# First mixer of a two-layer encoder: attention in pairs of heads, placed between the half blocks of a reordered input projection and of an output projection that begins with the finished heads

**Profiler page.** One profiled execution on the slowest core, in us unless ns is written; L12 is line 12 of the kernel. 1 busy time (PEld: TensorE's weight loads), 2 busy tenths in 40 slices (PEclk: granted clock), 3 DMA queues, 4 the chain that ended last, 5 costly groups with the idle time before them and its releaser, 6 DMA issues.

```text
span 1519.2 us, 20854 instructions
## 1 busy us (share of the span) xinstructions
PE 1471.8 (97%) x7832; PEld 1248.3 (82%) x7832; DVE 1173.6 (77%) x994; ACT 979.4 (64%) x904; POOL 21.2 (1%) x41
## 2 busy tenths in 40 slices
PE   6999999999998899999999999999999999999997
PEld 6976899998986688888888888888888888888885
DVE  6476545445675688888888888889888888888887
ACT  5345433443753477777777777777777777777775
POOL 1000000000001000000000000000000000000000
PEclk9999999999999899999999999999999999999999
DMA  9631455644354499899989989989999998998982
GB/s 318 244 112 32 162 189 188 194 144 139 119 173 158 146 378 380 322 352 386 368 314 377 376 311 379 371 311 377 374 325 348 385 372 307 372 382 307 371 324 95
DMA packets 198192, 428.42 MB, mean 282 GB/s; under 512 B 8805, under 2 KB 39041, under 8 KB 198146
## 3 DMA queue, kind: packets, MB, share of 16 engines
q1 hardware_dynamic: 198146, 427.79, 78.4%
HBM read 426.71 MB, written 1.05 MB: 282 GB/s over the span
## 4 chain that ended last, share of the span: by engine, by line
PE 90%; DVE 4%; ACT 3%; issue 2%; DMA 1%; POOL 0%; SPq 0%; DVEq 0%; POOLq 0%; ACTq 0%
PE ps L1307 27%; PE ps L1309 27%; PE ps L1308 27%; PE ps L1743 1%; DVE w_lo L1255 1%; PE ps L1712 1%; ACT w_hi L746 1%; PE ps L1408 1%; PE ps L1787 1%; PE ps L1382 1%; DMA raw<-mem_kv 1%; PE ps L1396 0%; PE ps L1419 0%; PE ps L1680 0%; PE ps L1627 0%
## 5 line engine op out<-in xcount | busy, mean ns | idle before, releaser
L1255 DVE TENSOR_TENSOR w_lo<-raw,w_hi 128x2048 fp32r<-128x2048 f32 (+1 forms) x224 | 442.5, 1985 | 61.6 <-ACT w_hi L746 61.0
L746 ACT ACTIVATE w_hi<-raw 128x2048 fp32r<-128x2048 f32 (+1 forms) x224 | 372.7, 1672 | 130.3 <-PE ps L1309 130.2
L1307 PE MATMUL ps<-w_hi,xt_hi 128*128 128x512 f32 (+2 forms) x1064 | 413.4, 389 | 2.6 <-DVE xt_lo L1142 1.5
L1309 PE MATMUL ps<-w_hi,xt_lo 128*128 128x512 f32 (+2 forms) x1064 | 407.0, 383 | 0.0
L1308 PE MATMUL ps<-w_lo,xt_hi 128*128 128x512 f32 (+2 forms) x1064 | 406.1, 382 | 0.0
L1255 DVE TENSOR_TENSOR w_lo<-arena,w_hi 128x2048 fp32r<-128x2048 f32 x144 | 295.6, 2053 | 29.6 <-ACT w_hi L746 29.0
L746 ACT ACTIVATE w_hi<-arena 128x2048 fp32r<-128x2048 f32 x144 | 248.7, 1727 | 82.4 <-PE ps L1309 82.1
L850 DVE TENSOR_TENSOR w_lo<-raw,w_hi 128x2048 fp32r<-128x2048 f32 (+2 forms) x69 | 149.8, 2172 | 162.9 <-ACT w_hi L515 162.9
L1307 PEld LDWEIGHTS ps<-w_hi,xt_hi 128*128 128x128 f32 x1064 | 200.1, 188 | 42.6 <-DVE w_lo L1255 3.6
L515 ACT ACTIVATE w_hi<-raw 128x2048 fp32r<-128x2048 f32 (+2 forms) x69 | 125.4, 1820 | 165.2 <-PE ps L1309 156.2
L1309 PEld LDWEIGHTS ps<-w_hi,xt_lo 128*128 128x128 f32 x1064 | 200.0, 188 | 38.2
(11 more groups left out here) (221 smaller groups left out, 1232.8 us busy)
## 6 DMA issues: line engine op xcount, KB each, us to landing
raw<-exp_gate SPq DMA_DIRECT2D x74, 1024.0 KB, 5.5
raw<-exp_up SPq DMA_DIRECT2D x48, 1024.0 KB, 5.7
arena<-exp_down SPq DMA_DIRECT2D x48, 1024.0 KB, 5.3
arena<-exp_up SPq DMA_DIRECT2D x40, 1024.0 KB, 7.0
raw<-exp_down SPq DMA_DIRECT2D x40, 1024.0 KB, 6.5
arena<-exp_gate SPq DMA_DIRECT2D x24, 1024.0 KB, 7.0
raw<-exp_up SPq DMA_DIRECT2D x32, 512.0 KB, 4.8
raw<-even_gate SPq DMA_DIRECT2D x11, 1024.0 KB, 5.4
```

Of the source, the lines that this page charges most:

```text
L746: ins = act.activation(w_hi[:, n % CUT, at:at + src.shape[1]], src, ACT.Copy)
L1255: ins = dve.tensor_tensor(w_lo[:, n % CUT, cols], src, w_hi[:, n % CUT, cols].bitcast(F32), ALU.subtract)
L1307: pe.matmul(dst, a[0], b[0], start=start, stop=False, skip_group_check=shared)
L1309: return pe.matmul(dst, a[1], b[0], start=False, stop=stop, skip_group_check=shared)
```

**Starting point.**

| what | us |
|---|---|
| median of 3 runs | 1519.97 (1519.82 to 1524.59) |
| the profiled execution's own time | 1521.01 |
| its span, first to last instruction | 1519.2 |
| TensorE busy in the span | 1471.8 |
| DVE busy | 1173.6 |
| ACT busy | 979.4 |

**Task.**

```python
u = rms_norm(h, even_norm1[j])
q, k, v, qm = jnp.split(u @ even_w_in[j], [768, 1536, 2304], axis=-1)    # even_w_in: 1024 x 2560
mix = neighbourhood_attention(q, k, v, even_rpb[j])      # 12 heads of 64, bias and column mask
mo = memory_attention(qm, mem_k, mem_v)                  # 4 heads of 64 over 256 memory rows
h = h + jnp.concatenate([mix, mo], axis=-1) @ even_w_out[j]              # even_w_out: 1024 x 1024
h = h + swiglu(rms_norm(h, even_norm2[j]), even_w_gate[j], even_w_up[j], even_w_down[j])
```

**Patch.** The input projection takes its blocks in the order 4, 1, 2, 0, 3 and has one place in PSUM (banks 0 and 1) for all of them. Attention works on pairs of heads in the order memory pairs 6 and 7, then 4, 5, 0, 1, 2, 3. A pair's four score matmuls stand side by side in two banks, its four output matmuls too, in one bank. There are two score buffers in SBUF in place of three, one bank for the turn and one for the output. The pieces of the pairs stand between the half blocks of the input projection and of the output projection. The scale 1/8 goes into the copies of q. The output projection takes the second half of the contraction first (pairs 4 to 7), for both column halves, and then the first half as pairs 0 to 3 become ready. The cuts in ACT's and DVE's queues, the adds and the mean squares are placed anew. The diff, cut to its core:

```diff
+IN0_BLOCKS = (4, 1, 2, 0, 3)
+OUT0_BLOCKS = ((0, 1), (1, 1), (0, 0), (1, 0))
+PAIRS0 = (6, 7, 4, 5, 0, 1, 2, 3)
...
@@ ACT
+            def exps(m):
+                for a in range(2):
+                    n = 2 * m + a
+                    act.wait_ge(scores_max, n + 1)
+                    if PAIRS0[m] >= 6 and m >= 1:
+                        act.wait_ge(probs_turned, n - 1)
+                    for t in range(TT):
+                        src = ps[:, 2 + a, T * t:T * (t + 1)] if PAIRS0[m] >= 6 else s_a[:, a, t, :]
+                        act.activation(s_a[:, a, t, :], src, ACT.Exp, bias=stat[:, n, t, 0:1],
+                                       accum_out=stat[:, n, t, 1:2]).then_inc(probs_exp, 1)
...
+            high_to(S_IN0 + CUT)
+            in0_copy(0)
+            high_to(S_IN0 + 1 + CUT)
+            exps(0)
+            high_to(S_IN0 + 2 + CUT)
+            in0_copy(1)
+            probs_high(0, 0)
+            probs_high(0, 1)
+            exps(1)
+            high_to(S_IN0 + 3 + CUT)
...
+            for m in (4, 5):
+                mixed_high(m)
+                probs_high(m + 1, 0)
+                probs_high(m + 1, 1)
+                exps(m + 2)
+                high_to(S_OUT0 + m - 4 + CUT)
+            mixed_high(6)
+            probs_high(7, 0)
+            probs_high(7, 1)
+            mixed_high(7)
             def norm_after_out(i, slot0, added):
                 for c in range(2):
-                    high_to(slot0 + 2 * c + 1 - c + CUT)
+                    if i == 4:
+                        high_to(slot0 + 2 * c + 1 - c + CUT)
+                    else:
+                        high_to(slot0 + 2 + c + CUT)
                     for t in range(TT):
                         act.wait_ge(out_added, added + 2 * c + t + 1)
                         mean_squares(i, h, [(t, c)])
@@ DVE
+            low_to(S_IN0 + 1 + CUT)
+            bias_copy(4, 6)
+            scores_shifted(0)
+            low_to(S_IN0 + 2 + CUT)
+            probs_scaled(0)
+            in0_copy(1)
+            bias_copy(6, 8)
+            scores_shifted(1)
+            low_to(S_IN0 + 3 + CUT)
+            probs_scaled(1)
+            bias_copy(8, BIAS_GROUPS)
+            mixed_low(0)
...
+            scores_shifted(5)
+            low_to(S_IN0 + 9 + CUT)
+            probs_scaled(5)
+            for m in (4, 5):
+                mixed_low(m)
+                scores_shifted(m + 2)
+                low_to(S_OUT0 + m - 4 + CUT)
+                probs_scaled(m + 2)
+            mixed_low(6)
+            mixed_low(7)
             dve.wait_ge(tables_in, 16)
-            add_out(S_OUT0, 0, 2)
+            for c in range(2):
+                low_to(S_OUT0 + 2 + c + CUT if c == 0 else S_OUT0 + 2 + CUT)
+                for t in range(TT):
+                    if t == 0:
+                        dve.wait_ge(out_bank, c + 1)
+                    else:
+                        dve.wait_ge(slot_done, S_OUT0 + 3 + c)
+                    hs = h[:, t, 512 * c:512 * (c + 1)]
+                    dve.tensor_tensor(hs, hs, out0_ps(c, t), ALU.add).then_inc(out_added, 1)
+            low_to(S_OUT0 + 3 + CUT)
             norm(2, h)
@@ PE
+            def scores(m):
+                if m >= 1 and PAIRS0[m - 1] >= 6:
+                    pe.wait_ge(probs_exp, 4 * m)
+                elif m >= 1:
+                    pe.wait_ge(scores_max, 2 * m)
+                for t in range(TT):
+                    for a in range(2):
+                        r, head = slice(HEAD * a, HEAD * (a + 1)), 2 * PAIRS0[m] + a
+                        ins = pe.matmul(ps[:, 2 + a, T * t:T * (t + 1)], q_of(head)[r, tok[t]], k_of(head)[r, :],
+                                        start=True, stop=True)
...
+            in0_block(1, 1)
+            bias_products(6, 8)
+            turn_probs(0, 0)
+            scores(1)
+            turn_probs(0, 1)
+            in0_block(2, 0)
+            turn_probs(1, 0)
+            bias_products(8, BIAS_GROUPS)
+            heads_out(0)
+            turn_probs(1, 1)
+            in0_block(2, 1)
+            heads_out(1)
+            in0_block(3, 0)
+            scores(2)
+            in0_block(3, 1)
+            turn_probs(2, 0)
+            scores(3)
+            turn_probs(2, 1)
+            in0_block(4, 0)
+            heads_out(2)
+            turn_probs(3, 0)
+            scores(4)
+            turn_probs(3, 1)
+            in0_block(4, 1)
...
+            pe.wait_ge(mix_lo, 4)
+            out0_products(0, range(4, 8))
+            heads_out(4)
+            turn_probs(5, 0)
+            scores(6)
+            turn_probs(5, 1)
+            out0_products(1, range(4, 8))
+            heads_out(5)
+            turn_probs(6, 0)
+            scores(7)
+            turn_probs(6, 1)
+            pe.wait_ge(mix_lo, 6)
+            out0_products(2, range(0, 2))
+            heads_out(6)
+            out0_products(3, range(0, 2))
+            turn_probs(7, 0)
+            pe.wait_ge(mix_lo, 7)
+            out0_products(2, range(2, 3))
+            turn_probs(7, 1)
+            out0_products(3, range(2, 3))
+            heads_out(7)
+            pe.wait_ge(mix_lo, 8)
+            out0_products(2, range(3, 4))
+            out0_products(3, range(3, 4))
-            project_out(S_OUT0, 2, [(mix_lo, 4), (mix_lo, 8)])
             turn(2)
```

More of the change, by code:

```diff
@@ L424, in _ @@
                 sp.dma_start(rp_a[q:q + RPB_C], rpb).then_inc(rpb_in, 16)
[L425 removed]
+            halves(S_IN0, even_in, 512 * IN0_BLOCKS[0], 512)
             sp.dma_start(cst[:, EARLY:], tables[:, EARLY:]).then_inc(tables_in, 16)
@@ L535, in turned_high @@
                                    ACT.Copy).then_inc(xt_hi_ready, 1)
[L537 to L557, removed]
@@ L571, in _, with in0_copy @@
                 act.activation(mkT[:, b, :], ps[:, 4 + b, 0:T], ACT.Copy).then_inc(kv_copied_a, 1)
[L573 to L581, removed]
+            def in0_copy(b):
+                act.wait_ge(slot_done, S_IN0 + 2 * b + 2)
+                c = IN0_BLOCKS[b]
+                src = ps[:, 0, :]
                 if c < 3:
@@ L879, in turned_low @@
                                       ALU.subtract).then_inc(xt_lo_ready, 1)
[L881 to L896, removed]
-                        settle()
[L898 to L912, removed]
@@ L964, in in0_copy @@
                 elif c == 3:
-                    dst = v0[:, 1, 0:512]
+                    dve.tensor_copy(v0[:, 1, 0:512], ps[:, 1, :]).then_inc(in0_copied_v, 1)
                 else:
[L967 to L989, removed]
@@ L1469, in _ @@
-                project(S_IN0 + 2 * c, gs, halves=range(1, 2), second=(1, 3))
-                if c < 2:
-                    bias_products(4 * c + 2, 4 * c + 4)
+                project(S_IN0 + 2 * b, gs, fresh=[(xt_lo_ready, 8)] * 2 if b == 0 else None,
+                        halves=range(half, half + 1), second=(1, 3))
+            in0_block(0, 0)
+            pe.wait_ge(kv_copied_v, 1)
+            pe.wait_ge(rp_parts, 7)
+            bias_products(0, 2)
+            in0_block(0, 1)
+            bias_products(2, 4)
@@ new lines, in _ @@
+            in0_block(1, 0)
+            bias_products(4, 6)
+            pe.wait_ge(kv_copied_a, 2)
+            scores(0)
+            in0_block(1, 1)
[11 more added lines that the diff above has]
+            in0_block(3, 0)
@@ new lines, in _, with out0_products @@
+            scores(2)
[9 more added lines that the diff above has]
+            in0_block(4, 1)
+            heads_out(3)
+            turn_probs(4, 0)
+            scores(5)
+            turn_probs(4, 1)
+            def out0_products(j, ks):
+                c, half = OUT0_BLOCKS[j]
+                w = slot(S_OUT0 + j, 4)
+                pe.wait_ge(lo_ready, S_OUT0 + j + 1)
+                for t in range(TT):
+                    for k in ks:
+                        a = part(xt, k, tok[t]) if k < 4 else part(hT, (k - 4) // 2, slice(T * (k % 2) + P * t, T * (k % 2) + P * (t + 1)))
+                        ins = mul3(out0_ps(c, t), a, part(w, k % 4), j < 2 and k == ks[0], k == 3)
+                    if k == 3 and t == 0:
+                        ins.then_inc(out_bank, 1)
+                if k in (3, 7):
+                    ins.then_inc(slot_done, 1)
```

236 lines of the change are left out of this document (147 added, 89 removed).

**Outcome.** The edit cost 0.79% of the run time.

The changed kernel takes 1533.48 us (median of 5 runs, 1527.67 to 1536.49) after 1519.97 (5 runs, 1518.82 to 1524.59): a ratio of 1.0079, with a 95% interval of 1.0051 to 1.0107. It is slower by 13.5 us between the medians, and by 12.0 by the ratio; forecast was 1532, in a range of 1523 to 1539. The profiled execution took 1536.49 around a span of 1534.7, the longest of the five, so its trace shows 15.5 us more than the profiled execution of before (1521.01).

The account below looks back on a forecast made before the run. The pairs' chain through ACT and DVE was taken to bound the mixer, using up TensorE's saving. The end's 8.2 plus the clock's 3.7 made 11.9: 1532.9 from the profiled 1521.01, 1532 against the median; range 1523 to 1539.

Parts of the forecast that it names:

- TensorE's pieces: Mixer attention: paired scores and outputs cost about one head's time each, 14.4 us less TensorE work.
- the fourth rival: Output products of a pair: the two heads don't overlap, 1.0 more for pairs 0, 1 and 7, 1535; chance 0.04.
- The third rival: Mixer, on the other side: cuts slip out of the pairs' chain, products end at 146, 1512; chance 0.15.
- The chain: Attention pairs: both cuts lie between scores and turn, 9.1 us from scores' end to turn, some 10.7 per pair.
- the walk: Mixer timeline from 31.9: idle 0.65 and 2.5 in the first two pairs, later 3.2, products end at 162.2.
- the clock's part: Mixer: lower TensorE clock after gaps of 2.5 and 3.2 us, 2.1 and 1.6, together 3.7 of 0 to 6.8.
- What was costed at nothing: Mixer: block order, loads, the 1/8 scale, single place for a block's products and early blocks' bias, no price.
- The end: Output projection's end: feed-forward cuts ahead of adds and squares delay the norm's turn to 172.1, 8.2 after 163.94.
- the second rival: Mixer: clock also falls in the four gaps of 1.5 to 1.9, 1.6 more each, 1538.5; chance 0.22.
- The first rival: Mixer: the clock holds in both larger gaps, leaving 8.2 alone, 1528; chance 0.22.
- The fifth: Attention: chain 0.7 shorter for six pairs by better overlap of heads, clock holds, 8.2 - 4.2, 1524; chance 0.07.

Follow-up runs that it names:

- the version with both parts: Changed kernel with scaling before low cuts, adds, squares and norm before feed-forward cuts, first feed-forward low cut between the last two pairs' low parts: 1507.81 us, ratio 0.9908.
- the run with fillers: Changed kernel with unused identity transposes on TensorE in the gaps before the first turn of pairs 2 to 7: 1530.00 us, ratio 1.0055.
- the end alone: Changed kernel with only the mixer's end rearranged, adds, squares and norm ahead of the feed-forward cuts: 1526.48 us, ratio 1.0036.

**Why the prediction was right, and where it was off.**

**TensorE's pieces.** Scores of a pair take 1.07 (88.77 to the next piece), outputs 1.02. That the outputs overlap fully speaks against the fourth rival. The saving of 14.4 us is borne out by the version with both parts, whose products end at 147.6. The forecast's own sum for that case was added up wrongly: 161.7 - 14.4 - 1.6 + 1.6 is 147.3, and not about 146. The third rival rests on that, and should have said 1513; the forecast itself doesn't use it.

**The chain.** Forecast were 9.1 us from the end of the scores to the turn and 10.7 per pair. Measured: 9.0 (scores(2) start at 88.77, end 1.07 later, turn at 98.84) and 10.65 (110.90 to 121.55 to 132.21, and 143.98 to 154.63) where the clock held. The forecast gaps were 1.5 to 1.9 and 3.2; measured 1.42 to 1.85 and 2.98, with 0.09 ahead of pair 3's turn, where slow products filled the gap. The early part of the walk was off: 0.18 and 1.88 us of idle time in place of 0.65 and 2.5 in the first two pairs, with 0.83 behind ACT's high part (75.51), which the walk didn't have. (For the first, the walk's own numbers, 55.0 and a chain of 9.1 less 1.6, give 62.5 and not 62.95; it started at 62.26.) The first bias products start 0.4 earlier than the walk has them (37.33 for 37.74), and in all scores(2) end at 89.8, not 90.3. The products end at 165.8; less the clock's part below, 4.2, that is 161.6 for a forecast of 162.2. What was costed at nothing stayed so in this kernel: of TensorE's waits in the loop none is for a block's copies, a bias or a load. With the low cut behind the scaling it didn't: there the wait for a block's copy is 0.82, near the 0.8 at which the forecast priced an uncovered copy.

**The end.** Forecast was a turn at 172.1 without the clock's part, 175.8 with its 3.7; measured 176.73. Of the difference 0.9 is POOL: the forecast let the norm start when the last low cut was done, 174.92 here, but it started at 175.83, since POOL's work came only behind that cut. That is the step that failed, by that much: the forecast let POOL's work run unhindered beside the low cut, done at its 171.0. The hole itself, from the last product to the turn, was forecast at 9.9 (162.2 to 172.1) and is 10.93.

**The clock.** Here the size was right and the places were not, so that the size fits is luck. Forecast: it falls behind the first gap of 2.5 and the second of 3.2, for 2.1 and 1.6. In the profiled execution it held behind the first (first row), and fell at 98, 132 and 156:

```profile
72.19 0.66 PE L1487 MATMUL ps<-cst,arena 128*128 128x128 f32 x4 [1.88 <-DVE arena L943]
...
99.89 2.08 PE L1473 MATMUL ps<-arena 64*128 64x256 f32 x8
...
132.97 2.08 PE L1473 MATMUL ps<-arena 64*128 64x256 f32 x8
...
157.82 1.06 PE L1487 MATMUL ps<-cst,arena 128*128 128x128 f32 x4
```

What these cost: the turns of pairs 2 and 3 lie 12.06 apart and those of pairs 5 and 6 11.77, over 10.65: 1.4 and 1.1. From the first late quarter to the last outputs it was 5.02 (155.69 to 160.71) after 3.39 in the version with both parts (139.13 to 142.52): 1.6. Together 4.2 for a forecast of 3.7, and just what the run with fillers has less in the same stretch. Behind the same gap of 1.86 to 1.88 at 72 us the clock held in three of the traces (the changed kernel, the end alone, the outputs head by head) and fell in three: with the doubled products, with fillers and with the last low cut moved it was 0.86, 0.72 and 0.57 from 72 to 84. These three ran on one chip, and two of those that held on another; whether that plays a part is not shown. Within the one profiled execution, too, a gap of 1.4 to 1.9 us sometimes brings the lower level and sometimes not: behind 1.85 and 1.62 it fell, behind 1.88, 1.58 and 1.42 it held. With the gap of 2.98 that makes three falls, where the forecast had two and the second rival six.

**From the mixer to the span.** The forecast took the 11.9 us as final. On the trace the feed-forward part starts 12.7 later, but runs at full clock (1.00 from 180.69 on, after 0.90 in the same 19 us of before), which gives back 1.9. A stretch at half clock from 399 to 402 that before didn't have takes 1.7 away again: at a memory pair's scores in layer 1 (440.00 after 427.12) the difference is 12.9. Behind the gap of 2.07 that both kernels have there (471.20 here, 458.34 before) the lower level lasts 10.2 us after 3.4, and with that the span is 15.5 longer. The five runs differ in the same way: from 1527.67 us with a mean clock of 0.987 to 1536.49 with 0.978. The last 2.6 us of the profiled execution (15.5 less 12.9) come with such stretches, which the forecast didn't have. That 11.9 for the mixer lies so near the 13.5 of the medians is in part luck: it holds because the 1.9 and the 1.7 behind the mixer nearly cancel.

**The rivals.** The one on the other side, cuts slipping out of the chain, is not what happened, but it gave the price of moving them: forecast 1512 (1513 by the right sum), measured 1514.33 when the low cut was put behind the scaling. The first rival (clock holds, 1528) lies near the run with fillers, 1530.00, whose clock fell once more, early. The fifth, a chain 0.7 shorter, is out by the measured 9.0.

**What to carry to other kernels.**

When one engine's pieces get shorter, first walk the latency of the loop through the other engines, in the order of their queues, and set it beside what is left of that engine's work between two steps: here 9.0 us against 7.5, on an engine that was 97% busy. Independent work (a weight's cut) that stands in an in-order queue between two links of such a chain is a link of it; putting it behind the link cost two waits of 0.8 us and gave 19 us, some 4 of them from the clock. A version with some work doubled tells whether that work counts in a stage, if the trace or executions of equal mean clock are compared, and not the medians alone: here roughly 2 of 7 us in one placement, and all 7 in the other.

**What the runs showed that was not expected.**

- A POOL instruction that takes 0.30 us alone took 1.78 beside a DVE subtraction of two SBUF tiles of 2.29 us; a norm whose scale comes from POOL waits for that.
- Two heads' output products take 1.02 us in either order of issue, and a second set behind them 0.87.
- The granted clock after idle gaps of 1.4 to 1.9 us is not the same from execution to execution: after 1.86 to 1.88 us at 72 it held in three traces and fell in three, and behind one and the same gap of 2.07 the lower level lasted 3.4 us in one trace and 10.2 in another.
